# Reordering small pieces of work at stage boundaries and in the mixing stages of a twelve-stage fp32 transformer kernel

### What is the reference?

```python
def swiglu_ffn(h, w_gu, w_down):
    a, b = jnp.split(h @ w_gu, 2, axis=-1)
    return (jax.nn.silu(a) * b) @ w_down
...
def conv_mixer(ab, dw, db, ln_g, ln_b):
    a, gt = jnp.split(ab, 2, axis=-1)
    h = a * jax.nn.sigmoid(gt)
    h = lax.conv_general_dilated(h, dw[:, None, :].astype(h.dtype), window_strides=(1,),
                                 padding=[(CONV_K - 1, 0)], dimension_numbers=('NWC', 'WIO', 'NWC'),
                                 feature_group_count=BRANCH_W) + db
    return jax.nn.silu(layernorm(h, ln_g, ln_b))
...
    for l in range(DEPTH):
        h = swiglu_ffn(rmsnorm(x, ffn1_pre_g[l]), ffn1_w_gu[l], ffn1_w_down[l])
        x = x + 0.5 * rmsnorm(h, ffn1_post_g[l])
        h = mixing_sublayer(rmsnorm(x, mix_pre_g[l]), w_in[l], gm_v_g[l], gm_ws[l], gm_b[l],
...
        x = x + rmsnorm(h, mix_post_g[l])
        h = swiglu_ffn(rmsnorm(x, ffn2_pre_g[l]), ffn2_w_gu[l], ffn2_w_down[l])
        x = x + 0.5 * rmsnorm(h, ffn2_post_g[l])
```

### What does the change do?

It makes these edits. (1) In block 1's mixing stages the transposes of the gated convolution input and their evacuation move from unit 5 to unit 4, right behind the VectorE product they read; banks are renamed accordingly, and three of the 31 taps move to unit 5. (2) At the end of block 1's feed-forward stages and of all mixing stages, VectorE splits the whole next unit ahead of `normed_rest`, where two halves stood around it. (3) In the output product, TensorE waits once for two pairs of merged channels where it waited for each, and in block 1 two chunks of another output part are done ahead of `ready(s, o + 2)`. (4) The loads of three constants and of the first post-norm gains are issued once unit 1 has landed, ahead of the bias table, where they followed unit 4. (5) The first `ada_w` load of an f1 stage is issued behind the small loads, and no longer waits for `hi` of unit 5. (6) The split of unit 5 moves ahead of `hidden(0, 1)` and `hidden_rest(0, 1)`. (7) The first attention `pv` waits for `lnx`, a later product, in place of `ln vr`.

```diff
--- before.py
+++ after.py
@@ -54,13 +54,13 @@
 
-SIDE1 = {2: ["gm0"], 4: ["convh"], 5: ["convt", "gm1"], 6: ["pool0"], 7: ["pool1", "taps"], 8: ["idx 0", "taps"], 9: ["idx 1", "taps"],
+SIDE1 = {2: ["gm0"], 4: ["convh"], 5: ["gm1", "taps"], 6: ["pool0"], 7: ["pool1", "taps"], 8: ["idx 0", "taps"], 9: ["idx 1", "taps"],
...
 TAPS = 31
-TAPS_AT = {7: 3, 8: 3, 9: 3, 10: 3, 11: 2, 12: 3, 13: 3, 14: 2, 15: 3, 16: 2, 17: 2, 18: 2}
+TAPS_AT = {5: 3, 7: 3, 8: 3, 9: 2, 10: 2, 11: 2, 12: 3, 13: 2, 14: 2, 15: 3, 16: 2, 17: 2, 18: 2}
...
@@ -586,19 +586,12 @@
                                        bass.AP(g_dram.tensor, P * (1 - t), [[1, P], [512, 4], [1, T]])).then_inc(bias_in, 16)
-                    pool.wait_ge(raw_ready[4], 32)
-                    for dst, src in ((tri, i["tri"]), (causal, i["causal"]), (RC.rearrange("p a b -> p (a b)"), i["rcount"])):
-                        pool.dma_start(dst, src).then_inc(const_in, 16)
-                    load_post(s)
...
                     load_pre(s.index + 1)
-                    pool.wait_ge(hi_ready, s.base + 6)
-                    if s.index and s.key in ADA_BODIES:
-                        load_ada(ada_first(s.key))
...
@@ -637,6 +630,7 @@
                     pool.wait_ge(pe_done, at("pe", "TB 2"))
+                if s.kind == "f1" and s.key in ADA_BODIES:
...
@@ -708,6 +702,10 @@
             m.stage = "setup"
+            pool.wait_ge(raw_ready[1], 32)
+            for dst, src in ((tri, i["tri"]), (causal, i["causal"]), (RC.rearrange("p a b -> p (a b)"), i["rcount"])):
+                pool.dma_start(dst, src).then_inc(const_in, 16)
+            load_post(STAGES[0])
...
@@ -835,8 +833,8 @@
                 hidden(1, 0)
+                split_hi(s, 5)
                 hidden(0, 1)
-                split_hi(s, 5)
...
@@ -934,10 +932,10 @@
                     nc.scalar.activation(BH[:, 0:2, :], BT, ACT.Copy).then_inc(act_done, done("act", "bh b0"))
-                elif work == "convt":
+                elif work == "convh":
...
                     act.wait_ge(pool_done, at("pool", "pads", m.stage[:2] + "f1"))
-                    nc.scalar.activation(CH[:, :, 30:30 + T], ps[:, 6, :].rearrange("p (c t) -> p c t", c=2), ACT.Copy).then_inc(act_done, done("act", "convt"))
+                    nc.scalar.activation(CH[:, :, 30:30 + T], ps[:, 5, :].rearrange("p (c t) -> p c t", c=2), ACT.Copy).then_inc(act_done, done("act", "convt"))
...
@@ -1141,7 +1139,7 @@
                 dve.wait_ge(hi_ready, n + 1)
-                part = slice(1024, 8 * VU_N if (s.kind, s.block, u) == ("m", 1, V_U) else 2048) if k else slice(0, 1024)
+                part = slice(1024 * k, 1024 * k + 1024)
...
@@ -1326,8 +1324,8 @@
                 gate_times_up(0, 1)
+                split_lo(s, 5)
                 hidden_rest(0, 1)
-                split_lo(s, 5)
...
@@ -1365,9 +1363,13 @@
                     norm(s, 0)
-                    split_lo_half(STAGES[s.index + 1], 1, 0)
-                    normed_rest(s, 0)
-                    split_lo_half(STAGES[s.index + 1], 1, 1)
+                    if s.block == 1:
+                        split_lo(STAGES[s.index + 1], 1)
+                        normed_rest(s, 0)
+                    else:
+                        split_lo_half(STAGES[s.index + 1], 1, 0)
+                        normed_rest(s, 0)
+                        split_lo_half(STAGES[s.index + 1], 1, 1)
...
@@ -1493,7 +1495,7 @@
                     dve.wait_ge(act_done, at("act", f"ev {CONV_G}"))
-                    nc.vector.tensor_tensor(CA, SG, ps[:, 5, :].rearrange("p (t c) -> p t c", t=2), ALU.mult).then_inc(dve_done, done("dve", "convh"))
+                    nc.vector.tensor_tensor(CA, SG, ps[:, 2, :].rearrange("p (t c) -> p t c", t=2), ALU.mult).then_inc(dve_done, done("dve", "convh"))
...
@@ -2044,11 +2045,11 @@
                     last.then_inc(pe_done, done("pe", "mixed"))
-                elif work == "convt":
+                elif work == "convh":
...
                         for t in range(2):
-                            last = nc.tensor.transpose(ps[:, 6, T * c + P * t:T * c + P * t + P], CA[:, t, P * c:P * c + P], ident)
+                            last = nc.tensor.transpose(ps[:, 5, T * c + P * t:T * c + P * t + P], CA[:, t, P * c:P * c + P], ident)
...
@@ -2086,7 +2087,7 @@
                     values(k, lambda t, e: VT[:, t, 64 * (2 * k + e):64 * (2 * k + e) + 64], True, True,
-                           (dve_done, at("dve", "bl 4" if k else "ln vr")))
+                           (dve_done, at("dve", "bl 4" if k else "lnx")))
...
@@ -2221,8 +2222,7 @@
                     n = 140 if s.block == 2 and u == VG_U else T
-                    bank = {3: 4, 2: 5}.get(u, u)
-                    return tokens(ps[:, bank, n * t:n * t + n], u, n, 0, n, t, chunks)
+                    return tokens(ps[:, 4 if u == 3 else u, n * t:n * t + n], u, n, 0, n, t, chunks)
...
@@ -2252,23 +2252,22 @@
                 ready(s, o)
-                pe.wait_ge(dve_done, at("dve", "yl 0"))
-                out_part(o, 0, range(0, 2))
                 pe.wait_ge(dve_done, at("dve", "yl 1"))
-                out_part(o, 0, range(2, 4))
+                out_part(o, 0)
...
                 out_part(o, 1).then_inc(unit_used, 1)
+                if s.block == 1:
+                    pe.wait_ge(dve_done, at("dve", "gated 2"))
+                    out_part(o + 1, 1, range(0, 2))
                 ready(s, o + 2)
-                pe.wait_ge(dve_done, at("dve", "yl 2"))
-                out_part(o + 2, 0, range(0, 2))
                 pe.wait_ge(dve_done, at("dve", "yl 3"))
-                out_part(o + 2, 0, range(2, 4)).then_inc(pe_done, done("pe", "out 0 0"))
+                out_part(o + 2, 0).then_inc(pe_done, done("pe", "out 0 0"))
...
                 out_part(o + 3, 0).then_inc(pe_done, done("pe", "out 0 1"))
-                out_part(o + 1, 1).then_inc(unit_used, 1)
+                out_part(o + 1, 1, range(2 if s.block == 1 else 0, 4)).then_inc(unit_used, 1)
...
```

### Where does the old version spend its time?

How to read it: one execution, slowest core, us unless ns; L and a number is a source line. 1 busy time by engine, 2 the same in 40 slices (tenths; PEclk the granted TensorE clock), 3 DMA queues, 4 the chain that set the end, 5 groups by cost and what they waited for, 6 DMA issues and landing times.

```text
span 2438.3 us, 33855 instructions
## 1 busy us (share of the span) xinstructions
PE 2405.9 (99%) x13857; PEld 2053.8 (84%) x13857; DVE 1652.4 (68%) x2158; ACT 1200.2 (49%) x1448; POOL 233.3 (10%) x334
## 2 busy tenths in 40 slices
PE   8999999999999999999999999999999999999998
PEld 6888998888788999788778899888878889988887
DVE  4786878777786697778678665574555456557454
ACT  4435564434444547443443456944444345694442
POOL 2000003000200000300110001210001000121000
PEclk9999999999999999999999999999999999999999
DMA  8885556786887555788588665356656556535653
GB/s 289 290 299 167 173 173 208 260 308 222 290 293 237 162 183 160 240 277 301 182 287 307 199 170 155 126 187 207 198 183 202 188 169 172 155 127 193 208 181 112
DMA packets 371529, 514.23 MB, mean 211 GB/s; under 512 B 23712, under 2 KB 312726, under 8 KB 371376
## 3 DMA queue, kind: packets, MB, share of 16 engines
q1 hardware_dynamic: 344976, 415.80, 52.9%
q0 software_dynamic: 26400, 96.28, 11.1%
HBM read 510.89 MB, written 1.13 MB: 210 GB/s over the span
## 4 chain that ended last, share of the span: by engine, by line
PE 90%; DVE 5%; DMA 2%; POOL 1%; ACT 1%; issue 1%; SPq 0%; POOLq 0%; DVEq 0%
PE ps L1769 83%; PE ps L1820 2%; DMA raw<-in_ffn_w_gu 1%; DVE lo L1137 1%; PE ps L1960 1%; DVE lo L1145 1%; PE ps L1970 1%; POOL arena L510 1%; DVE NL L1246 1%; PE ps L1932 1%; PE ps L1979 1%; DMA raw<-in_ffn_w_in 1%; PE ps L1796 0%; ACT hi L743 0%; DVE X L1189 0%
## 5 line engine op out<-in xcount | busy, mean ns | idle before, releaser
L1137 DVE TENSOR_TENSOR lo<-raw,hi 128x2048 fp32r<-128x2048 f32 x382 | 875.3, 2294 | 222.9 <-ACT hi L743 221.7
L743 ACT ACTIVATE hi<-raw 128x2048 fp32r<-128x2048 f32 (+2 forms) x393 | 751.2, 1912 | 173.1 <-PE ps L1769 97.5
L1769 PE MATMUL ps<-hi,NH 128*128 128x512 f32 (+4 forms) x1792 | 686.4, 383 | 13.7 <-DVE lo L1137 7.7
L1769 PE MATMUL ps<-lo,NH 128*128 128x512 f32 (+4 forms) x1792 | 676.3, 377 | 0.0
L1769 PE MATMUL ps<-hi,NL 128*128 128x512 f32 (+4 forms) x1792 | 676.2, 377 | 0.0
L1769 PEld LDWEIGHTS ps<-hi,NH 128*128 128x128 f32 x1792 | 337.1, 188 | 88.3 <-DVE lo L1137 13.6
L1769 PEld LDWEIGHTS ps<-hi,NL 128*128 128x128 f32 x1792 | 337.4, 188 | 67.4
L1769 PEld LDWEIGHTS ps<-lo,NH 128*128 128x128 f32 x1792 | 337.7, 188 | 62.6
L1769 PE MATMUL ps<-NH,hi 128*128 128x256 f32 x1312 | 374.2, 285 | 0.0
L1769 PE MATMUL ps<-NL,hi 128*128 128x256 f32 x1312 | 368.0, 280 | 0.0
L1769 PE MATMUL ps<-NH,lo 128*128 128x256 f32 x1312 | 367.6, 280 | 0.0
(11 more groups left out here) (314 smaller groups left out, 2131.9 us busy)
## 6 DMA issues: line engine op xcount, KB each, us to landing
raw<-in_ffn_w_in SPq DMA_DIRECT2D x176, 512.0 KB, 4.8
raw<-in_ffn_w_gu SPq DMA_DIRECT2D x174, 512.0 KB, 5.1
arena<-in_ada_w POOLq DMA_DIRECT2D x72, 1024.0 KB, 7.5
raw<-in_w_in SPq DMA_DIRECT2D x92, 512.0 KB, 4.6
raw<-in_ffn_w_down SPq DMA_DIRECT2D x88, 512.0 KB, 4.4
raw<-in_ffn_w_out SPq DMA_DIRECT2D x88, 512.0 KB, 4.1
raw<-in_mix_w_in SPq DMA_DIRECT2D x86, 512.0 KB, 4.7
raw<-in_w_branch SPq DMA_DIRECT2D x16, 512.0 KB, 4.1
```

The costliest lines, as they stand in the source:

```text
L743: last = nc.scalar.activation(dst, src, ACT.Copy)
L1137: last = nc.vector.tensor_tensor(dst, src, part.bitcast(F32), ALU.subtract)
L1769: last = nc.tensor.matmul(dst, a, b, start=start and k == 0, stop=stop and k == 2, skip_group_check=skip)
```

### What were the times without the change?

| | value |
|---|---|
| median of three runs | 2438.32 us (2437.62 to 2440.1) |
| the profiled execution | 2440.1 us, span 2438.3 us |
| TensorE busy | 2405.9 us (99%) |
| VectorE busy | 1652.4 us (68%) |
| ScalarE busy | 1200.2 us (49%) |
| GpSimd busy | 233.3 us (10%) |
| DMA | 514.23 MB, mean 211 GB/s |
| granted TensorE clock | 0.998 |
| VectorE, one operation on 128x256 (L1264) | 0.419 us |
| VectorE, one operation on 128x2048 (L1137) | 2.294 us |
| TensorE, matmuls with 256 columns (L1769), start to start | 96 in 11.36 us |

### What was predicted before the run?

TensorE, busy 2405.9 of 2438.3 us, was taken to bound the kernel. Terms of +7.4, +2.5 and +1 us, less 1 us, with the output product about zero, were summed to +10 us; forecast 2447.5 us, range 2441.5 to 2451.5.

### Faster or slower?

New time over old: 1.0098, so slower.

| | before | changed |
|---|---|---|
| median | 2439.21 us (2437.62 to 2444.17) | 2462.93 us (2459.87 to 2465.5) |
| ratio | 1 | 1.0098, 95% interval 1.0086 to 1.011 |
| profiled execution | 2440.1 us, span 2438.3 us | 2469.69 us, span 2467.9 us |
| TensorE busy | 2405.9 us | 2415.4 us |
| waits of TensorE in the list below, summed | 24.4 us | 44.3 us |

The change made the kernel slower by 1.0%, about 24 us. The profiled execution of the changed kernel is 7 us above its median, so its single waits are read as places and sizes, and the sizes of the edits are taken from timed runs.

A forecast was written before the change was run, and what follows sets the result against it.

The forecast's parts named there:

- the sign: Whole kernel: slower; chances 0.83 slower by over 0.2%, 0.14 within 0.2%, 0.03 faster by over 0.2%.
- Convolution: Two block 1 mixing stages: TensorE stands about 2.7 us before VectorE's product, pooling 1 us later; +7.4 us in all.
- The prediction's other side: Shifted stage entry: VectorE reaches the convolution product 2.7 us sooner, no stand; ada load and output waits return 3 us; 2436 us.
- Constants at the start: Kernel start: early constants compete with the starting weight units, whose load takes 9.29 us; +1 us.
- The earlier ada load: Stage 20f1: a 13.62 us weight load shares DMA with it, ending in a 1.8 us wait; gives back 1 us.
- The output product: Output product: waits longer for its first pair but fills the wait for the third part; about zero.
- Stage boundaries: Eight boundaries: whole split replaces a 1.22 us half, NL begins near 0.9 us later, part absorbed; +2.5 us in all.

### Why the prediction had the sign and the convolution right and the size wrong

The outcome was 24 us slower, where about 9 us were forecast. Its largest single cause is that the convolution's transposes now come in TensorE's queue ahead of the product they read: with that edit alone the kernel took 2448.88 us, +8.3 us (ratio 1.0034, 1.0023 to 1.0045). All the other edits together made +15.1 us (1.0062, 1.0043 to 1.0082), and the two add up to nearly the whole. Of these others the output product with `pv`, the constants and the ada load make about 14 us.

- **Convolution, said to be +7.4 us: right, cause and size.** The claim was that TensorE reaches the transposes 2.7 us before VectorE has the product, and that pooling then comes about 1 us late in each of two stages. Alone, the edit showed stands of 2.8 and 2.5 us and pooling waits of 0.5 and 0.7 us. With the product moved ahead of one 2.3 us split on VectorE the stands fell to 0.8 us in all and the time to 1.001 of before. What was not priced is the clock. In the changed kernel the granted clock was 0.58 for 4 us after the stand of 3.05 us. With the edit alone, the five executions whose mean clock was 0.999 ended below 2448 us and the five at 0.996 to 0.998 above 2450 us; which stands made the difference between them is not shown, and the kernel before varies with its clock too.
- **The prediction's other side, that a shifted entry of the stage would let VectorE come 2.7 us sooner, so that no stand appears: did not happen.** In the changed kernel, with all edits in, TensorE ended the unit ahead of the transposes at 247.9 us and VectorE began the product at 250.20 us; the stand was 3.05 us, and 2.5 us in the other stage.
- **Constants at the start, said to be +1 us: right in cause, mis-sized.** With the constants loaded early alone the kernel took +3.7 us (1.0006 to 1.0025). The load named in the prediction, 9.29 us for the third weight unit (unit 2, counted from 0), was not the one that was hit. The next took 12.21 us, VectorE split it from 25.94 us where it did from 22.45 us, TensorE's longest wait for `lo` went from 0.8 to 2.9 us, and the granted clock over 20 to 32 us was 0.82 where it was 1.00. In the kernel before that split ended at 24.7 us and TensorE came for it at about 24.9 us (an estimate, from its arrival at 25.36 us with the early loads less the 0.45 us by which that execution started later): the unit had next to no slack, and the prediction did not ask for it.
- **The earlier ada load, said to give back 1 us: this step failed.** With that edit alone, which also moves the small loads of the stage, the kernel took +3.7 us (1.0003 to 1.0027). The reasoning looked at one stage that waited 1.8 us, 20f1. That wait was not a fixed one: in five profiles with the old place it was 0.7 to 1.8 us, in three with the new place 1.1 to 2.2 us, so nothing was given back. In the twin stage 11f1, where the profile before had no such wait, the load was issued at 630.82 in place of 637.04, ahead of a weight load that then took 13.63 us, and TensorE waited 2.7 us; in the changed kernel with all edits one wait there was 4.4 us. The old wait for the split of unit 5 held the 2 MB back until unit 6 was loaded (ScalarE rounded it from 637.61 us without waiting for it), and let them run beside the load of unit 8, whose delay TensorE did not feel in four of five profiles; in the fifth it waited 2.8 us. So the times show the cost, and the profiles make its way through 11f1 likely. The Trainium skill, DMA: Bandwidth & Descriptors, Queues, rings and completion order, says that each DMA engine takes turns between the queue rows that have work; the 13.63 us of the weight load beside the ada load, against a median of 5.1 us for the kernel's loads of this kind, agrees with that.
- **The output product, said to come out even, and pv, not priced: this step failed too.** Together they cost a ratio of 1.0027 (1.0016 to 1.0037), 4.8 to 6.6 us. The filled wait for `lo` was real: two waits of 0.8 us went. But two new ones of 0.8 us came at the end of the same stages, and waiting for two pairs of merged channels raised the waits for NL from 2.2 to 4.9 us, with new ones of 0.8 and 0.6 us in the two mixing stages of block 2, which showed none before. A stage without a wait in the trace is not a stage with slack. And `pv` waits for three more dependent VectorE operations, 1.3 and 1.1 us; the prediction left that line out of the sum.
- **Stage boundaries, said to be +2.5 us: not shown alone.** The remainder after the other runs is about 1 us, with an error of some 7 us. Waits for NL at entry were 7.2 and 8.1 us in the two profiles with the whole split ahead, and 2.1 to 5.0 us in the six without it; those for `lo` were 4.7 and 4.6 us, of which 3.4 and 3.2 us fall in the first stage with its early constants, against 6.2 us and more in the six. So waits moved from one kind to the other; how much is left stays open.

In one line: the sum of the prediction, +10 us (its forecast of 2447.5 us is 9.2 us above the kernel before), held the term with a clear row behind it and lacked about 3 us at the start, 5 us at the ada load and 5 to 7 us at the output and `pv`.

### What carries over to other kernels?

In a kernel whose critical engine is 99% busy, the absence of a wait says nothing of its margin: for each wait that an edit moves earlier or ties to a later product, read when the product ends and when the queue arrives. Do it in every stage that runs that code, not in the one where a wait is already seen, and look at more than one execution: the wait of 1.8 us that was to be shortened here was 0.7 us in another. A gate that holds a large background load back until the next critical load has landed may look idle and still be worth microseconds (here about 4, with a wide interval). Where work of a helper engine moves on the critical queue, move its producer ahead of bulk work in the helper's own queue; here that swap took the stands from 5.3 to 0.8 us.

### What did the hardware show that was not expected?

The cost of a stand is not only its length. After 3.05 us the granted clock averaged 0.58 over the next 4 us; after 2.28 us in the output product it averaged 0.66 over 5 us; in the kernel before, over 4 us around and after a wait of 1.82 us, it averaged 0.72. After a stand of 2.8 us in another kernel's profile it stayed at 1.00. The executions of the kernel with the earlier transposes alone came out in two groups of time, five below 2448 us at a mean clock of 0.999 and five above 2450 us at 0.996 to 0.998; the means of the groups are 4.3 us apart. That is half of the 8.3 us that the edit costs, so a single execution can show too little of it.
